# One float32 load of x for the first half, and the first output projection tile by tile

## The edit

- `hr` of the first half is loaded once, in three pieces, uncast, on SP's queue; ACT (channel chunks 0 to 3) and DVE (4 to 7) cast each piece into `hb`. DVE's casts stand in its program after the small `DT` computations and between the builds of the band matrices. The later load of `hr` for tiles 0 to 2 is gone. The parameter table PT is queued behind the first piece of x.
- 16 boundary columns become a piece of x of their own, loaded with a cast at the start.
- The convolution of the second half is evicted by DVE instead of ACT, and its results are fetched back 8 groups later instead of 6.
- The first output projection goes tile by tile over four resident weight groups, instead of weight group by weight group over three tiles. After its first tile that tile's main LayerNorm is queued, and then the second half's `lna`, which was queued ahead of the projection before. Main LayerNorms of the other two tiles follow with `base=9`.
- The first half's `lna` is spread over four steps a tile instead of three.

```diff
@@ -47,7 +47,7 @@
 HB_T = HT // PH
 TB_T = TT // PH
 XQ = HB_T + 2 * HX // PH
-XP = [0, 352, 700, HT + HX, HT + TT, HT + 2 * TT, T]
+XP = [0, 352, 700, HT, HT + HX, HT + TT, HT + 2 * TT, T]
 
 PVECS = [
     ("b_in_ab", 12), ("conv_a_bq", 16), ("norm_a_g", 4), ("norm_a_b", 4),
@@ -501,7 +501,7 @@
 
     def hb_keys(a, b):
         ks = [("hb", i) for i in segs(a, b)]
-        ks += [("hbx", i) for i in range(len(XP) - 1) if XP[i] < b and XP[i + 1] > a]
+        ks += [(x, i) for x in ("hbx", "hby") for i in range(len(XP) - 1) if XP[i] < b and XP[i + 1] > a]
         return ks
 
     def hr_keys(c, a, b):
@@ -699,15 +699,21 @@
                     sab=lambda: dcol("sab", ln_idx), outs=[] if final else [("hb", i) for i in segs(a, b)],
                     after=(store if final and (span is None or span[1] != T) else None))
 
-    def out_proj(h, src, first_group, ln_idx, final, side=(), **chain):
+    def out_proj(h, src, first_group, ln_idx, final, side=(), mid=None, **chain):
         side = list(side)
         otl = out_tiles(STAGES[ln_idx])
         lo = otl[3 * h][0]
         tiles = [h * 3 + i for i in range(3)]
         fold = ln_idx == 0
-        for gi in range(4):
-            wslot, wk = a_group(first_group + gi)
-            for t in tiles:
+        n0 = a_use["i"]
+        slots = [a_group(first_group + gi, ahead=3 - gi) for gi in range(4)] if mid else []
+        order = [(gi, t) for t in tiles for gi in range(4)] if mid else [(gi, t) for gi in range(4) for t in tiles]
+        for gi, t in order:
+            if mid:
+                wslot, wk = slots[gi]
+            elif t == tiles[0]:
+                wslot, wk = a_group(first_group + gi)
+            if True:
                 a, b = otl[t]
                 n = b - a
                 for ocl in range(2):
@@ -725,16 +731,35 @@
                             op0=ALU.mult, op1=ALU.add),
                             reads=[kb, "DT"] + hr_keys(oc, a, b), writes=hr_keys(oc, a, b))
                 S.pe_unit()
+                if mid and t == tiles[2]:
+                    a_prefetch(n0 + 4 + gi)
                 if side:
                     side.pop(0)()
+                if mid and t == tiles[0] and gi == 3:
+                    ln_chain([main_ln_item(ln_idx, t, final)], base=2, per=5, merge=3, lead=1)
+                    mid()
         while side:
             side.pop(0)()
-        ln_chain([main_ln_item(ln_idx, t, final) for t in tiles], **chain)
+        ln_chain([main_ln_item(ln_idx, t, final) for t in (tiles[1:] if mid else tiles)], **chain)
 
     def load_x(i):
         a, b = XP[i], XP[i + 1]
         S.op("pool", lambda e: e.dma_start(out=hb[:, :, a:b], in_=xT[:, :, a:b], max_dma_last_dim=4096),
              writes=[("hbx", i)], dma=("s_xb", i))
+
+    def load_xf(i):
+        a, b = XP[i], XP[i + 1]
+        S.op("sp", lambda e: e.dma_start(out=hr[:, :, a:b], in_=xT[:, :, a:b]), writes=[("xf", i)], dma=("s_xf", i))
+
+    def cast_x(i):
+        a, b = XP[i], XP[i + 1]
+        for eng, c0 in (("act", 0), ("dve", 4)):
+            if eng == "act":
+                S.op("act", lambda e: e.activation(out=hb[:, 0:4, a:b], in_=hr[:, 0:4, a:b], func=AF.Copy),
+                     reads=[("xf", i)] + [k for c in range(4) for k in hr_keys(c, a, b)], writes=[("hbx", i)])
+            else:
+                S.op("dve", lambda e: e.tensor_copy(out=hb[:, 4:8, a:b], in_=hr[:, 4:8, a:b]),
+                     reads=[("xf", i)] + [k for c in range(4, 8) for k in hr_keys(c, a, b)], writes=[("hby", i)])
 
     def load_hr(t0, n):
         for t in range(t0, t0 + n):
@@ -799,9 +824,6 @@
                         in_=xd[h, j].rearrange("(k c) q t -> c k q t", k=4)[:, :, q, :]),
                         reads=[("xd", h, j)], writes=[("xq", j, q)], dma=("dX", j))
 
-            if h == 1:
-                load_hr(0, 3)
-
         def p_u():
             pc = 0 if h == 0 else AW - HALO
             if h == 1:
@@ -826,7 +848,7 @@
             if h == 1:
                 load_hr(5, 1)
             else:
-                for i in (3, 4, 5):
+                for i in (4, 5, 6):
                     load_x(i)
 
         def pool_list():
@@ -856,6 +878,7 @@
             stage = arena[:, CAT0:CAT0 + 16 * HB_T] if h == 0 else arena[:, 0:16 * HB_T]
             stage = stage.bitcast(F32).rearrange("p (s t) -> p s t", s=8)
             skeys = ([("msrc", c, t) for c in range(4) for (_, _, t) in otiles] + [("abuf", j, x) for j in range(4) for x in (0, 1, 2, "pad")])
+            lag = 6 if h == 0 else 8
             for g in range(16):
                 j, k = g // 4, g % 4
                 bc, kc_ = bank()
@@ -868,17 +891,21 @@
                     return inst
                 S.op("pe", conv, reads=[("mxg", g)] + [("xq", j, q) for q in range(PH)], writes=[kc_])
                 sg, ks = stage[:, g % 8, :], ("stg", g % 8)
-                S.op("act", lambda e, bc=bc, g=g, sg=sg: e.activation(out=sg[:, 0:HB_T], in_=bc[:, 0:HB_T], func=AF.Identity,
-                                                                      bias=pcol("conv_a_bq", g), scale=1.0),
-                     reads=[kc_, "PT"], writes=[ks] + (skeys if g == 0 else []))
+                ev = dict(reads=[kc_, "PT"], writes=[ks] + (skeys if g == 0 else []))
+                if h == 0:
+                    S.op("act", lambda e, bc=bc, g=g, sg=sg: e.activation(out=sg[:, 0:HB_T], in_=bc[:, 0:HB_T], func=AF.Identity,
+                                                                          bias=pcol("conv_a_bq", g), scale=1.0), **ev)
+                else:
+                    S.op("dve", lambda e, bc=bc, g=g, sg=sg: e.tensor_scalar(out=sg[:, 0:HB_T], in0=bc[:, 0:HB_T],
+                                                                             scalar1=pcol("conv_a_bq", g), scalar2=None, op0=ALU.add), **ev)
                 S.op("sp", lambda e, g=g, sg=sg: e.dma_start(out=cd[h, g], in_=sg[:, 0:HB_T]),
                      reads=[ks], writes=[("cd", h, g)], dma=("dCw", g))
                 S.pe_unit()
                 if side:
                     side.pop(0)()
-                if g >= 6:
-                    fetch(g - 6)
-            for g in range(10, 16):
+                if g >= lag:
+                    fetch(g - lag)
+            for g in range(16 - lag, 16):
                 fetch(g)
 
         def pool_unit(a, b, t, g):
@@ -933,12 +960,13 @@
                          reads=keys[c] + ["PT"] + RB_KEYS, writes=[("msrc", c, t)] + ([("stg", i) for i in range(8)] if c == 0 and a == lo else []))
                 items.append(dict(src=src, keys=keys, nch=4, n=TT, ones=ones4, epi=epi, outs=[("msrc", c, t) for c in range(4)],
                                   xr=RB_KEYS, view=phase_view))
-            ln_chain(items, base=8 if h == 0 else 7, per=3, split0=False, lead=1, merge=3)
+            ln_chain(items, base=8, per=4 if h == 0 else 3, split0=False, lead=1, merge=2 if h == 0 else 3)
 
         def p_out():
             out_proj(h, lambda kc, sa, n: cat(h, kc, sa, n), GA_M0OUT, 0, final=(n_stages == 1),
                      side=[lambda: None] * 7 + [lambda: load_hr(3, 1), lambda: None, lambda: load_hr(4, 1)] if h == 0 else [],
-                     **(dict(base=5, per=5, merge=3, lead=1) if h == 0 else dict(base=8, lead=4, stride=4)))
+                     mid=(lambda: stage_m0(1, ["lna"])) if h == 0 else None,
+                     **(dict(base=9, per=5, merge=3, lead=1) if h == 0 else dict(base=8, lead=4, stride=4)))
 
         for p in ph:
             {"in": p_in, "u": p_u, "conv": p_conv, "lna": p_lna, "out": p_out, "pool": lambda: [f() for f in pool_list()]}[p]()
@@ -1219,16 +1247,15 @@
                  reads=[("cv", j, 2) for j in range(8)], writes=[("gsave", j) for j in range(8)])
         out_proj(h, lambda kc, sa, n: ybuf[:, kc, sa:sa + n], GA_M1OUT, 2, final=(n_stages == 3), base=4, lead=2, stride=(1 if h == 0 else 4))
 
+    load_xf(0)
     S.op("sp", lambda e: e.dma_start(out=PT[:, :], in_=pt_d[:, :]), writes=["PT"], dma="s_pt")
+    S.op("sp", lambda e: e.dma_start(out=wtab[:, :], in_=ttab_d[:, 0:NTAB]), writes=["wtab"], dma="s_wt")
+    load_xf(1)
+    load_xf(2)
     S.op("sp", lambda e: e.dma_start(out=CT[:, :], in_=ctab_d[:, 128:256]), writes=["CT"], dma="s_ct")
-    S.op("sp", lambda e: e.dma_start(out=wtab[:, :], in_=ttab_d[:, 0:NTAB]), writes=["wtab"], dma="s_wt")
+    a_prefetch(0)
     S.op("pool", lambda e: e.dma_start(out=mask[:, :], in_=ttab_d[:, NTAB:NTAB + 32]), writes=["mask"], dma="s_mk")
-
-    load_x(0)
-    a_prefetch(0)
-    load_x(1)
-    load_x(2)
-    a_prefetch(2)
+    load_x(3)
     a_prefetch(3)
     S.op("pool", lambda e: e.dma_start(out=poolw[:, :, :], in_=poolw_d[:, :, :]), writes=["poolw"], dma="s_pw")
     S.op("dve", lambda e: e.memset(ones8[:, :], 1.0 / 1024.0), writes=["ones"])
@@ -1267,14 +1294,16 @@
         S.op("dve", lambda e, cbi=cbi, d0=d0: e.tensor_tensor(out=DT[:, d0:d0 + 22], in0=DT[:, d0:d0 + 22],
```

(8 more changed lines are left out.)

## The computation

```python
def mixer_ab(x, ...):
    h = x @ w_in + b_in                                   # (B, L, D_IN_AB)
    a_val, a_gate, u_b = jnp.split(h, [D_A, 2 * D_A], axis=-1)
    a = a_val * jax.nn.sigmoid(a_gate)
    a = dwconv(a, conv_w, conv_b)                         # width 31
    a = jax.nn.silu(layer_norm(a, n_g, n_b))              # (B, L, D_A)
    p = multiscale_pool(u_b.reshape(bsz, length, N_POOL, POOL_C))   # windows 2, 4, 8, 16
    p = jnp.einsum("blgc,gcd->blgd", p, pool_w).reshape(bsz, length, D_B) * pool_scale
    return jnp.concatenate([a, p], axis=-1) @ w_out + b_out

for i in range(DEPTH):                                    # reference(), 2 layers
    m = mixer_ab(h, ...) if i % 2 == 0 else mixer_c(h, ...)
    h = layer_norm(DEEPNORM_ALPHA * h + m, mix_ln_g[i], mix_ln_b[i])
    f = conv_glu(h, ...)                                  # 1024 -> 2 x 2816 -> 1024
    h = layer_norm(DEEPNORM_ALPHA * h + f, ffn_ln_g[i], ffn_ln_b[i])
return h[:, N_META:]
```

## The kernel as it stood

| | us |
|---|---|
| median of 3 runs | 1569.59 (1557.76 to 1775.95) |
| the profiled execution's own time | 1549.37 |
| its span, slowest of 8 cores | 1547.8 (1534.6 to 1547.8) |
| PE busy | 1415.8 (91%) |
| DVE busy | 944.9 (61%) |
| ACT busy | 833.1 (54%) |
| PE busy, 0 to 300 us | 209.5 |
| DVE and ACT busy, 0 to 300 us | 144.5 and 146.7 |
| granted PE clock, mean of the core | 0.973 |

### One profiled run, no edit

One profiled execution on the slowest core, in us unless ns is written; L12 is line 12 of the kernel. 1 busy time (PEld: TensorE's weight loads), 2 busy tenths in 40 slices (PEclk: granted clock), 3 DMA queues, 4 the chain that ended last, 5 costly groups with the idle time before them and its releaser, 6 DMA issues.

```text
span 1547.8 us, 25150 instructions; the slowest of 8 cores (1534.6 to 1547.8 us)
## 1 busy us (share of the span) xinstructions
PE 1415.8 (91%) x9625; PEld 940.2 (61%) x9625; DVE 944.9 (61%) x1638; ACT 833.1 (54%) x1398; POOL 163.5 (11%) x308
## 2 busy tenths in 40 slices
PE   3978675799999999999999999999999999999996
PEld 1655453466666656666666666666666666666666
DVE  7314256668674248675238858966776424977757
ACT  0436547578873048785016506518787206686446
POOL 1101010011110001111000010000111001211100
PEclk9998898799999999999999999999999999999998
DMA  9798683174443434444443443443454544566512
GB/s 128 125 142 164 152 171 73 28 110 70 78 74 61 75 58 76 70 81 74 76 75 63 69 76 62 69 76 62 69 81 71 84 75 74 92 124 111 99 38 74
DMA packets 86517, 132.72 MB, mean 86 GB/s; under 512 B 5184, under 2 KB 46112, under 8 KB 86400
## 3 DMA queue, kind: packets, MB, share of 16 engines
q0 software_dynamic: 63664, 109.30, 44.4%
q1 hardware_dynamic: 22736, 21.80, 6.1%
HBM read 217.12 MB, written 14.79 MB: 150 GB/s over the span
## 4 chain that ended last, share of the span: by engine, by line
PE 73%; DVE 9%; DMA 8%; ACT 8%; issue 2%; SPq 1%; POOL 1%; ACTq 0%; DVEq 0%; POOLq 0%
PE ps L513 46%; PE ps L1046 15%; PE ps L520 5%; PE ps L1124 3%; DMA hb<-xT 3%; DMA poolw_sb<-poolw 2%; PE ps L578 2%; ACT zz L550 2%; DVE zz L556 1%; DMA xd<-arena 1%; DVE hr L605 1%; DVE hr L613 1%; ACT cb L987 1%; DVE cb L947 1%; ACT gb L983 1%
## 5 line engine op out<-in xcount | busy, mean ns | idle before, releaser
L513 PE MATMUL ps<-hb,ringA 128*128 128x344 bf16 (+9 forms) x5952 | 894.8, 313 | 46.5 <-DMA ringA<-wA 18.6
L513 PEld LDWEIGHTS ps<-hb,ringA 128*128 128x128 bf16 x5952 | 586.2, 99 | 350.9 <-issue 56.2
L689 ACT ACTIVATE hb<-hr,PT 128x344 bf16<-128x344 f32 (+4 forms) x144 | 96.4, 669 | 255.4 <-DVE hr L613 255.3
L1046 PE MATMUL ps<-arena,ringB 128*128 128x344 bf16 (+3 forms) x1584 | 232.4, 309 | 0.0
L983 ACT ACTIVATE gb<-ps,PT 128x344 bf16<-128x344 f32 (+3 forms) x264 | 143.9, 545 | 159.3 <-PE ps L513 159.0
L1046 PEld LDWEIGHTS ps<-arena,ringB 128*128 128x128 bf16 x1584 | 153.3, 97 | 78.6
L473 POOL DMA_DIRECT2D ringA<-wA x140 | 98.4, 704 | 880.2 <-PE ps L513 692.2
L1053 DVE SCALAR_TENSOR_TENSOR hr<-hr,DT,ps 128x344 f32<-128x344 f32 (+3 forms) x72 | 41.2, 572 | 175.4 <-PE ps L1046 175.4
L947 DVE SCALAR_TENSOR_TENSOR cb<-gb,PT,cb 128x1031 f32<-128x1031 bf16 (+3 forms) x60 | 77.6, 1293 | 98.4 <-ACT cb L987 98.4
L987 ACT ACTIVATE cb<-ps,DT,PT 128x344 f32<-128x344 f32 (+2 forms) x180 | 115.1, 639 | 8.6
L520 PE MATMUL ps<-arena,ringA 128*128 128x344 bf16 (+2 forms) x768 | 118.9, 318 | 0.8 <-DVE arena L1200 0.8
(11 more groups left out here) (113 smaller groups left out, 1138.3 us busy)
## 6 DMA issues: line engine op xcount, KB each, us to landing
ringA<-wA POOLq DMA_DIRECT2D x140, 512.0 KB, 5.4
ringB<-wB POOLq DMA_DIRECT2D x27, 704.0 KB, 6.9
hr<-xT POOLq DMA_DIRECT2D x6, 1376.0 KB, 14.9
cd<-arena SPq DMA_DIRECT2D x32, 129.0 KB, 10.6
ringB<-cd SPq DMA_DIRECT2D x32, 129.0 KB, 8.4
outT<-hr SPq DMA_DIRECT2D x2, 1376.0 KB, 8.6
hb<-wB POOLq DMA_DIRECT2D x10, 256.0 KB, 8.4
xd<-arena SPq DMA_DIRECT2D x8, 266.0 KB, 5.7
```

Source lines behind the costliest of these rows:

```text
L513: inst = pe.matmul(bk[:, 0:b - a], wslot[:, kc, c0:c0 + 128], hb[:, kc, a:b], start=(kc == 0), stop=(kc == 7))
L689: S.op("act", lambda e: e.activation(out=hb[:, c, a:b], in_=hr[:, c, a:b], func=AF.Identity, bias=pcol(bname, li * 8 + c), scale=pcol(gnam ...
L1046: inst = pe.matmul(bk[:, 0:n], wslot[:, kc, :], hid[:, kc, a - lo:a - lo + n], start=(kc == 0), stop=(kc == NFC - 1))
```

## Measured

Faster: a run takes 0.64% less time than it did.

| series | kernel | median us | kernel before, same series | ratio of the two | 95% interval |
|---|---|---|---|---|---|
| 1 | changed | 1551.46 | 1560.59 | 0.9936 | 0.9915 to 0.9957 |
| 3 | changed, again | 1545.36 | 1548.81 | 0.9974 | 0.9956 to 0.9992 |
| 3 | before, against itself | 1547.42 | 1548.81 | 0.9994 | 0.9963 to 1.0025 |

A series is a set of kernels timed together on one occasion. The change makes the kernel 0.3 to 0.6% faster: 9.1 us in the first series, 3.5 us when it was timed again. The forecast was 1,535 us, a gain of 27 us. The kernel before is itself 12 us quicker in the later series, so only the ratios compare across series. The medians are over all runs and the ratios over those in which no half of the chip ran at a lowered clock, so the one doesn't divide out to the other exactly.

What follows compares the result with a forecast made beforehand. In the first 310 us PE was taken to be bound by waits on others, with gains there reaching the end undiminished. 10 + 5 + 16 - 4 = 27 us off about 1,562 gave 1,535 us, range 1,510 to 1,559.

Steps and rivals of the forecast that it cites:

- 10 us for the second half's convolution: Second half's convolution: DVE taking over ACT's evictions and three 1,376 KB transfers leaving the queues gain 10 us.
- a loss of 4 us at the start: Kernel start: PE begins no later than 18.62 us but then stands until DVE is through, losing about 4 us.
- 5 us back from the convolution LayerNorm: PE's statistics matmuls, which waited 14.9 us for the convolution LayerNorm's DVE steps, should get back 5 us.
- 16 us from the crowded stretch: First tile's main LayerNorm leaves 240 to 280 us for 180 to 200; 16 of 19.4 us idle PE time recovered.
- the estimate of 4 to 5 us for the parameter table behind the first piece of x: Kernel start: PT queued behind some 1.4 MB of x delays DVE's beginning, 3.93 us before, by 4 to 5 us.
- the two named causes: Second half's convolution: DVE takes the evictions, and three transfers of 1,376 KB leave its data queues; together 10 us gained.
- finer steps and earlier data would shorten them: Convolution LayerNorm: finer steps and earlier data cut the statistics matmuls' 14.9 us of waits, giving back 5 us.
- moves from the crowded stretch into the idle one: First tile's main LayerNorm goes from 240 to 280 us into 180 to 200 us, where DVE was busy only 4.47 us.
- The rival: DVE becomes the bottleneck, PE's banks stay full, gaps move, start loses 8 us: about 1,568 us; no separate chance given.

## Looking back

### Why the prediction was wrong

The forecast was a gain of 27 us; measured were 9.1 us in one series and 3.5 us in another (ratios 0.9936 and 0.9974, both intervals below 1). The direction was right. Of the four terms of the sum, one had the right size (10 us for the second half's convolution) and three didn't: a loss of 4 us at the start, 5 us back from the convolution LayerNorm, and 16 us from the crowded stretch.

**Main cause.** Two things left the change nearly without effect. First, the largest term, 16 us for moving one LayerNorm of the output projection from a crowded stretch (240 to 280 us) into an idle one (180 to 200 us), measured about nothing: between the first and the second output projection PE's waits add up to 29.0 and 28.3 us, against 30.2 and 27.8 us before (medians over the cores of two traces each). Second, the new loading of x makes the first convolution start 11 to 12 us later (85.8 and 86.8 us instead of 74.7 and 74.8) and shortens the second half's convolution by as much (28.0 and 26.8 us instead of 38.1 and 39.5), and the two cancel. The new order of the output projection, put in alone with the old loading, changed nothing measurable (ratio 0.9993, 0.9973 to 1.0013); the new loading alone made the kernel slower (1.0039, 1.0010 to 1.0068). Together they gain a little, because the new order fills a wait that the new loading makes longer.

**The start: forecast a loss of 4 us, measured 11 to 12.** One step that failed is the estimate of 4 to 5 us for the parameter table behind the first piece of x: DVE's first operation on it moved from 3.93 to 18.04 us, and PE's first matmul from 18.62 to 27.65 us. Yet that wait wasn't what counted in the end. With the table first, the first matmul came back to 19.4 us and the convolution still began at 85.2 us. What the forecast left out is that DVE runs its program in order: casts that wait for x stood ahead of band-matrix builds that don't need x, and PE's buffers filled until DVE's first eviction at 52 to 53 us (42.3 us in the kernel before). With the casts moved behind builds (and tables and mask first) that eviction came at 42.2 us, the convolution at 81.7 us, and the kernel at ratio 0.9955 (0.9937 to 0.9973). The remaining 7 us aren't fully taken apart. On one core PE's third tile began 6.9 us later than before (42.25 instead of 35.35 us); x's third piece could be cast there only from 38.24 us, and DVE's cast of it stood behind builds for 3 us more. The forecast had no term for either.

**The second convolution: forecast 10 us, measured 10 and 12.7.** The size was right and one of the two named causes wrong. The forecast read it from 12.1 us of PE's waits for ACT's evictions, of which 9.7 us lay in the second half; but DVE's evictions did nothing: with ACT evicting and the new loading, the stretch took 26.7 us; with DVE evicting and the old loading, 41.6 us. What shortens it is the new loading, by all signs the three transfers of 1,376 KB that left. With them the first eviction waited for the input projection's data to go out, 6.5 to 12.7 us in two traces with ACT evicting and 12.4 to 17.5 us with DVE; without them at most 2.5 us, in five traces. The DMA engines were busy for 0.99 of the time from 140 to 160 us on one core with them and for 0.78 without. No run took away these transfers and kept the old start; but the stretch stayed at 27.2 us when the start came 4 to 5 us earlier.

**The convolution LayerNorm's waits: forecast 5 us back, measured none.** The step that failed is that finer steps and earlier data would shorten them. The wait of the statistics matmuls for its last steps went from 14.9 to 17.1 us on the slowest core, and that for the sums in front of them from 4.8 to 9.8 us. Why they grew wasn't tested.

**The crowded stretch: forecast 16 us, measured about none.** The step that failed is "moves from the crowded stretch into the idle one". DVE was idle from 180 to 200 us, but there was nothing for it to do: the first tile's LayerNorm needs that tile's output projection, which starts at 183.6 us before and 186.7 us after. Its statistics came at 203.3 us on one core. And what it passed moved back in its place: the statistics of the three convolution LayerNorms came at 222.9, 232.3 and 245.6 us there, instead of 211.5, 223.3 and 234.4 us. The same four LayerNorms and DVE's pooling sums still stand in front of the second output projection, in another order, and it began at 276.1 and 274.5 us instead of 273.1 and 270.7. PE was busy for 16.9 instead of 20.6 us between 240 and 280 us. The stretch behind it is 2.4 us shorter (37.8 us instead of 40.2 to the feed-forward), but the statistics of a fifth LayerNorm, 2.5 us on PE, now stand in front of the second output projection instead of behind its first matmuls, so that is work moved and not time won. What the new order is worth depends on the loading: with the new loading it brought the time from the first output projection to the feed-forward from 136.3 to 127.2 us, since PE then waited 11.9 us (median of the cores) for data on their way back from DRAM, against 6.9 and 4.7 us with the old loading; with the old loading it stayed at 127.6 us, against 130.0 and 126.7 us in the kernel before.

**The rival.** "The gaps merely move and the start loses 8 us" came nearest to the mechanism, with a start that lost even more. It was put at about 1,568 us (its own 8 us on 1,562 would make 1,570), a loss, because it gave the second convolution no gain.

**What stays open.** On the median core the traces show no gain by the feed-forward (313.6 and 311.1 us before, 313.9 and 312.3 after). The latest core gains 0.8 and 4.7 us (320.1 and 319.3 before, 319.3 and 314.6 after), and the metric is the slowest core; the new loading alone (326.1 us) and the casts behind the builds (309.3 us) rank by it as they do in time. That is about the size of the 3.5 us, though it rests on one execution for each trace. Why the first series shows 9.1 us, with the kernel before at 1,560.6 us there and 1,548 us later, no run here explains. The later two series ran on different chips and agree with each other; the chip of the first isn't on record. The traced execution of the kernel before took 1,549.4 us, below that series' range for it, so its trace can't say.

### What to carry to other kernels

Before counting an idle stretch as room for moved work, look up when that work's input exists: idle time ahead of the input is worth nothing, and work that must all be done before one point doesn't get shorter by changing places. When one load is made to serve two uses, list what each engine's program has behind the new waits: an operation that needs no new data belongs ahead of the one that waits, as long as it ends before the data come (builds put ahead of the third cast held that cast for 2 to 3 us after its data had landed), and removing the first wait of a chain gives nothing while a later one still holds. Two parts of a change can be worth zero and less than zero alone and something together, so time each alone before crediting either.

### What the runs showed of the hardware

- On the slowest core, tables of 228 and 288 KB queued behind a load of 1,408 KB on SP's queue landed 16.1 and 16.2 us after issue; ahead of such loads they took 2.8 and 5.0 us in the kernel before. Issuing the next two loads held SP for 11.80 us, against 0.70 us for the first.
- A cast of 1,408 float32 elements a partition to bfloat16 took 0.89 us on DVE and 1.38 us on ACT, so the place of the casts cost far more than the work of casting.
- ACT's table loads (which exchange its set of functions) took 1.28 us each, and in the changed kernel one stands in the chain of four of the five LayerNorms between 200 and 285 us. The Trainium skill, "ScalarE: Activation LUTs", section "What ACT_TABLE_LOAD costs", gives about 1283 ns for the load itself, which the trace bears out:

```profile
241.32 1.28 ACT L588 ACT_TABLE_LOAD   x1
...
246.13 1.28 ACT L957 ACT_TABLE_LOAD   x1
```
